# Rough scores of four heads for the last key block made inside attention, and the first head's shift made during the last keys

## The chip, the cores and the metric

The kernel runs on all 8 cores of one Trainium2 chip. Each core executes the same program on its own data, with no exchange between cores. The metric is the device time of the slowest core, in microseconds (us). Every core has five engines that run their own instruction streams in order and wait for one another through semaphores: TensorE (PE), VectorE (DVE), ScalarE (ACT), GpSimd (POOL) and SyncE (SP), which here issues the transfers.

## The reference, cut to what matters

One layer of a streaming encoder, sequence 2048, width 1024. One input projection feeds eight sliding-window heads and eight heads of forgetting attention; one output projection, then a gated MLP with a short convolution. The part that matters here is the forgetting attention: each logit carries a cumulative sum F of log forget gates, and the softmax is causal.

```python
def fox_mixer(q, k, v, log_f):
    F = jnp.cumsum(log_f.astype(jnp.float32), axis=1)
    Fk = F.transpose(0, 2, 1)
    ...
    def block(args):
        qi, Fi, i = args
        s = jnp.einsum("bqhd,bkhd->bhqk", qi, k).astype(jnp.float32) * (d ** -0.5)
        s = s + (Fi[..., :, None] - Fk[..., None, :])
        qpos = i * FOX_BLOCK + jnp.arange(FOX_BLOCK)
        s = jnp.where(kpos[None, :] <= qpos[:, None], s, -jnp.inf)
        p = jax.nn.softmax(s, axis=-1)
        return jnp.einsum("bhqk,bkhd->bqhd", p.astype(v.dtype), v)
```

The softmax needs a shift for each query that is near the maximum of its row. The kernel takes it from rough scores: one matmul per key tile with the rounded parts of keys and queries, plus the key's share of F, and the running maximum over all 16 key tiles of 128.

## The kernel before, in words

Each core owns two parts of 128 queries (with a halo of 2, so 260 columns). The program has three stages, written one after the other on every engine: `keys_and_values`, `forgetting_attention`, `output_and_mlp`.

**Stage 1, `keys_and_values`.** The sequence is taken in 8 blocks of 256 keys (order `BLOCKS`, the last one taken is block 0, tiles 0 and 1). For each block TensorE makes values and keys in 32 quarter steps of 6 to 9 matmuls. The table `STEPS` hangs small steps of other work on these quarters: window attention ("R", "T", "C", "S", "O", "D"), gates ("F"), norms ("B"), and "X", a rough score of one head and one key tile. An X step is one matmul on TensorE (`fox_rough`, L1211) into one of three PSUM banks (`ps_s`), which VectorE folds into the running maximum `fox_top` (`fox_maximum`, L1055). The X steps of the last block are placed one a quarter from `LAST - H + 1` on, so seven stand beside the last key matmuls and nine behind them. The keys of a block are copied and scaled by VectorE (L953), rounded by ScalarE into `k_hi` (L907), and the rest goes to `k_lo` (VectorE, L961). SyncE stores both parts (`store_k`, L713) for attention to load.

**Stage 2, `forgetting_attention`.** For each of 8 heads there are 6 groups of two units (`GROUPS`), 48 groups in all. TensorE makes the scores of a group (`score`, L1506 to L1511), ScalarE the exponentials (L1397), and the probabilities are split in two parts: a rounded one (by VectorE, L1430, for even groups and by ScalarE, L1387, for odd ones) and the rest (VectorE, L1437, "low"). TensorE then weighs the values (`weigh`, L148 to L150 through `three_passes`), two groups behind the scores (`LAG = 2`). Groups are called 0 to 47 here: 0 to 5 are head 0, 6 to 11 head 1. VectorE works in pairs: at an even group it does low of the group before, then high and low of this one; at groups 2, 3 and 4 of a head it also inverts and divides the head before (L1445, L1449).

The shift of a head comes from `tops`: four transposes of `fox_top` on TensorE (L1483, L1485) into one PSUM bank `ps_t`, a maximum over keys (`column`, L1411) and a diagonal matrix (`diagonal`, L1421) on VectorE. The shift of head h+1 is made during head h; the one of head 0 is made ahead of group 0, after all X steps.

**What sets the order.** Each engine's program is written out by hand in a fixed order, and a wait stops all that is behind it on its engine. Before the first scores TensorE waits for the queries (`q_in[0]`, four transfers of L1324), the keys of head 0 (`k_in`), the PSUM banks of stage 1 and the shift. ScalarE waits ahead of the first exponential until all keys are stored, since the buffer `prob` lies where `k_hi` and `k_lo` lay. SyncE issues `first_loads` (keys, values and queries of heads 0 and 1) first and the last block's `store_k` behind them.

## Time and profile before

| | |
|---|---|
| median of the 2 runs shown | 668.16 us (660.1 and 676.23) |
| time of the profiled execution | 660.8 us |
| its span (slowest core, core 3) | 659.2 us |
| TensorE matmul busy | 606.3 us, 92% of the span |
| VectorE busy | 443.6 us, 67% |
| ScalarE busy | 298.8 us, 45% |
| chain that ended last | TensorE 79%, VectorE 7%, ScalarE 5%, DMA 4% |

The times are those of the slowest core. The span is from the first to the last instruction of a core. The busy share of an engine is a mean over all stages; what an engine waits for is read from the rows of a stretch, where the number in square brackets is the idle time ahead of an instruction and the arrow names the instruction that ended it.

### The profile page before, as it was taken

How to read it: one execution, taken by the hardware profiler on the slowest of the kernel's cores; microseconds unless marked ns; L12 is line 12 of the kernel's file. 1: busy time of each engine (PE TensorE's matmuls, PEld its weight loads, DVE VectorE, ACT ScalarE, POOL GpSimd, SP SyncE). 2: the span in 40 equal slices, each digit the busy share in tenths (PEclk: the TensorE clock that was granted, in tenths of full speed). 3: DMA queues.
4: the chain of work that ended last, by engine and by line, in shares of the span. 5: the costliest groups of instructions: out<-in, count | busy, mean ns of one | idle time of the engine just before them, and what ended most of it. 6: DMA issues, size and time to landing. Idle time of an engine off the chain costs nothing.

```text
span 659.2 us, 15210 instructions; the slowest of 8 cores (649.6 to 659.2 us)
## 1 busy us (share of the span) xinstructions
PE 606.3 (92%) x4858; PEld 589.3 (89%) x4858; DVE 443.6 (67%) x867; ACT 298.8 (45%) x551; POOL 45.6 (7%) x113
## 2 busy tenths in 40 slices
PE   0999799999999999988799999998999999999991
PEld 0688699999999999987699999998999999999991
DVE  1777437546667477756567878558798777777754
ACT  3744222242332323211256777374676555665533
POOL 1000211011020310005000000000000000000000
PEclk9999799999999999999699999999999999999997
DMA  7758854555556362228799972272367555555302
GB/s 189 254 156 215 209 183 128 149 160 150 145 162 183 111 199 65 66 65 224 186 266 290 300 241 65 85 226 78 101 189 242 177 187 174 189 182 170 126 1 64
DMA packets 64245, 108.01 MB, mean 164 GB/s; under 512 B 5896, under 2 KB 44712, under 8 KB 62632
## 3 DMA queue, kind: packets, MB, share of 16 engines
q1 hardware_dynamic: 61416, 103.86, 53.1%
q10 hardware_dynamic: 2752, 3.18, 1.8%
q8 instruction: 42, 0.69, 0.4%
q14 instruction: 35, 0.29, 0.2%
HBM read 86.67 MB, written 20.35 MB: 162 GB/s over the span
## 4 chain that ended last, share of the span: by engine, by line
PE 79%; DVE 7%; ACT 5%; DMA 4%; issue 4%; DVEq 0%; ACTq 0%; SPq 0%
PE kv_v L1113 13%; PE mlp_units L150 5%; PE mlp_units L148 5%; PE mlp_units L149 5%; PE kv_k L148 5%; PE kv_k L150 4%; PE kv_k L149 4%; PE mlp_y L149 4%; PE mlp_y L148 4%; PE mlp_y L150 4%; PE fox_o L148 2%; PE kv_steps L1211 2%; PE fox_o L149 2%; PE fox_o L150 2%; PE fox_scores L1511 2%
## 5 line engine op out<-in xcount | busy, mean ns | idle before, releaser
L1113 PE MATMUL kv_v<-all_parts,attention_x_parts 128*128 128x256 f32 (+1 forms) x768 | 105.3, 288 | 2.0 <-DVE all_first_parts L972 2.0
L1113 PEld LDWEIGHTS kv_v<-all_parts,attention_x_parts 128*128 128x128 f32 x768 | 96.6, 188 | 2.6 <-issue 2.2
L148 PE MATMUL kv_k<-attention_x_parts,all_parts 128*128 128x256 f32 x256 | 76.0, 297 | 4.7 <-DVE all_parts L444 4.7
L1737 ACT ACTIVATE all_parts<-all_raw 128x1024 fp32r<-128x1024 f32 x56 | 59.4, 1064 | 35.7 <-PE mlp_units L150 17.3
L150 PE MATMUL kv_k<-attention_x_parts,all_parts 128*128 128x256 f32 x256 | 72.4, 283 | 0.0
L149 PE MATMUL kv_k<-attention_x_parts,all_parts 128*128 128x256 f32 x256 | 72.4, 283 | 0.0
L1813 DVE TENSOR_TENSOR all_parts<-all_raw,all_parts 128x1024 fp32r<-128x1024 f32 x56 | 68.4, 1222 | 0.8 <-ACT all_parts L1737 0.7
L1397 ACT ACTIVATE fox_prob<-fox_scores,attention_negF 128x260 f32<-128x260 f32 (+1 forms) x128 | 48.3, 424 | 41.3 <-PE fox_scores L1511 38.2
L1055 DVE SCALAR_TENSOR_TENSOR attention_fox_top<-kv_steps,kv_negF,attention_fox_top 128x260 f32<-128x260 f32 (+1 forms) x120 | 48.8, 412 | 24.7 <-PE kv_steps L1211 20.0
L148 PE MATMUL mlp_units<-mlp_h_hi,all_parts 128*128 128x260 f32 x192 | 54.1, 282 | 0.9 <-DVE mlp_h_lo L1847 0.9
L150 PE MATMUL mlp_units<-mlp_h_hi,all_parts 128*128 128x260 f32 x192 | 54.3, 283 | 0.0
L149 PE MATMUL mlp_units<-mlp_h_lo,all_parts 128*128 128x260 f32 x192 | 54.2, 282 | 0.0
L148 PEld LDWEIGHTS kv_k<-attention_x_parts,all_parts 128*128 128x128 f32 x256 | 49.1, 192 | 5.4 <-issue 5.2
L149 PEld LDWEIGHTS kv_k<-attention_x_parts,all_parts 128*128 128x128 f32 x256 | 49.2, 192 | 0.0
L150 PEld LDWEIGHTS kv_k<-attention_x_parts,all_parts 128*128 128x128 f32 x256 | 49.0, 191 | 0.0
L1437 DVE TENSOR_TENSOR fox_p_lo<-fox_prob,fox_p_hi 128x520 fp32r<-128x520 f32 x48 | 33.5, 698 | 20.3 <-ACT fox_p_hi L1387 14.9
L149 PE MATMUL mlp_y<-mlp_m_lo,all_parts 128*128 128x256 f32 x168 | 47.0, 280 | 0.0
L150 PE MATMUL mlp_y<-mlp_m_hi,all_parts 128*128 128x256 f32 x168 | 46.9, 279 | 0.0
L148 PE MATMUL mlp_y<-mlp_m_hi,all_parts 128*128 128x256 f32 x168 | 46.9, 279 | 0.0
L148 PE MATMUL kv_steps<-attention_x_parts,all_parts 128*128 128x260 f32 (+1 forms) x80 | 26.7, 334 | 21.2 <-DVE all_parts L386 21.2
L907 ACT ACTIVATE kv_k_hi<-all_raw 128x512 fp32r<-128x512 f32 x16 | 10.1, 633 | 72.2 <-DVE all_raw L953 70.3
L148 PE MATMUL fox_o<-fox_p_hi,all_parts 128*128 128x260 f32 (+1 forms) x128 | 37.6, 294 | 3.0 <-DVE fox_p_lo L1437 3.0
(270 smaller groups left out, 1739.0 us busy)
## 6 DMA issues: line engine op xcount, KB each, us to landing
all_raw<-w_a SPq DMA_DIRECT2D x22, 512.0 KB, 4.5
all_raw<-w_g SPq DMA_DIRECT2D x22, 512.0 KB, 4.8
all_raw<-w_down SPq DMA_DIRECT2D x22, 512.0 KB, 3.8
v_parts<-all_first_parts SPq DMA_DIRECT2D x32, 256.0 KB, 2.5
all_parts<-k_parts SPq DMA_DIRECT2D x8, 896.0 KB, 7.1
all_raw<-xT SPq DMA_DIRECT2D x6, 1024.0 KB, 5.2
all_raw<-x_rows SPq DMA_DIRECT2D x6, 1024.0 KB, 5.3
all_raw<-w_own SPq DMA_DIRECT2D x10, 512.0 KB, 11.4
```

Source lines behind the costliest of these rows:

```text
L148: nc.tensor.matmul(out, w_hi, x_hi, start=start, stop=False)
L149: nc.tensor.matmul(out, w_hi, x_lo, start=False, stop=False)
L150: return nc.tensor.matmul(out, w_lo, x_hi, start=False, stop=stop)
L907: nc.scalar.activation(k_hi[:, KEYS_AT[b], 2 * i:2 * i + 2], k_st[:, i], ACT.Copy).then_inc(k_hi_done, 1)
L1055: nc.vector.scalar_tensor_tensor(out, rough_scores, negF8[:, t, h:h + 1], out, ALU.add, ALU.max).then_inc(side_read, 1)
L1113: i = nc.tensor.matmul(ps_v[:, e, 0:cols.stop - cols.start], x[:, b % 2, k, t * P:(t + 1) * P], w[:, k, cols], start=first, stop=last)
L1211: i = nc.tensor.matmul(out[:, 0:Q - cols.start], k_hi[:, KEYS_AT[b], h // 2, t % TB * P:(t % TB + 1) * P], fox_q[:, h, cols], start=True, ...
L1397: i = nc.scalar.activation(prob[:, g % RING, at(u, offset, cols)], ps_s[:, u % BANKS, offset:offset + cols.stop - cols.start], ACT.Exp, sc ...
L1437: nc.vector.tensor_tensor(p_lo[:, g % RING], prob[:, g % RING], p_hi[:, g % RING].bitcast(F32), ALU.subtract).then_inc(lo_done, 1)
L1511: i = nc.tensor.matmul(scores, k_hl[h % KEYS][:, keys], q_ll[:, h, cols], start=False, stop=t not in NEAR_ENDS and last)
L1737: nc.scalar.activation(w_hi[n % PARTS], raw[:, n % RAWS], ACT.Copy).then_inc(w_hi_done, 1)
L1813: nc.vector.tensor_tensor(w_lo[n % PARTS], raw[:, n % RAWS], w_hi[n % PARTS].bitcast(F32), ALU.subtract).then_inc(w_lo_done, 1)
```

## The change

The X steps of the last key block for heads 4 to 7 (eight of them) are taken out of stage 1 and done as "late" steps in groups 2 to 5 of heads 0 and 1. Each is one matmul on TensorE into `ps_t` between the scores of the group and the weighing (L1260), and one maximum on VectorE at the end of its work for the group (L1272). As `ps_t` is one bank, each late matmul waits until VectorE has read the one before (`late_read`), and the first of each head until the transposed tops of the next head are read (`col_done`). The transposes of head 0 stand on TensorE four quarter steps before the end of the keys, its shift on VectorE three. The banks of the first scores are renumbered so that groups 0 and 1 use the value and key banks of stage 1. The buffers are laid out anew: ScalarE no longer waits for the last block's store, VectorE waits for its two halves ahead of low of groups 1 and 2. The queries `fox_q` and the keys `k_hi` become separate tiles.

```diff
+            if after < NB:
+                STEPS[after * CHUNKS * QUARTERS + (2 if b == 1 else 1) + 2 * n].append(("X", h, BLOCKS[b] * TB + t))
+            elif h < H // 2:
+                STEPS[LAST + 1 - H + n].append(("X", h, BLOCKS[b] * TB + t))
+    LATE_X = [(h, BLOCKS[-1] * TB + t) for h in range(H // 2, H) for t in range(TB)]
...
+            if s == LAST - 3:
+                dve.wait_ge(F_done, F_COUNT[place(REF)])
+                nc.vector.tensor_scalar(c["F_ref8"][:], acc[:, REF], 1.0 / SCALE, None, ALU.mult)
+                fox["first_shift"](dve)
...
-    return {"sync": sync, "gpsimd": gpsimd, "scalar": scalar, "vector": vector, "tensor": tensor,
+            if s == LAST - 4:
+                pe.wait_ge(side_read, TURN["X", 0, LATE_X[-1][1]] + 1)
+                fox["first_tops"](pe)
+
+    def late_rough(pe, n, out):
+
+        h, t = LATE_X[n]
+        pe.wait_ge(k_hi_done, 2 * NB)
+        if n:
+            pe.wait_ge(late_read, n)
+        nc.tensor.matmul(out, k_hi[KEYS_AT[-1]][:, h // 2, t % TB * P:(t % TB + 1) * P], queries_of(h)[:, 0:Q],
+                         start=True, stop=True).then_inc(late_done, 1)
+
+    def late_maximum(dve, n, rough_scores):
+
+        h, t = LATE_X[n]
+        out = c["fox_top"][:, h, 0:Q]
+        dve.wait_ge(F_done, F_COUNT[place(t)])
+        dve.wait_ge(side_read, X_OF[h][-1][0] + 1)
+        if n:
+            dve.wait_ge(late_read, n)
+        dve.wait_ge(late_done, n + 1)
+        nc.vector.scalar_tensor_tensor(out, rough_scores, negF8[:, t, h:h + 1], out, ALU.add, ALU.max).then_inc(late_read, 1)
...
+    LATE_AT = [(h, q) for h in range(2) for q in range(2, PER_HEAD)]
...
-    ps_s = m.ps("scores", [P, BANKS, 512])
+    ps_scores = m.ps("scores", [P, BANKS, 512])
+    BANK = (2, 3, 0, 1, 4)
+    bank = lambda u: ps_scores[:, BANK[u % BANKS]]
...
         kv["sums_done"](act)
-        for e in range(2):
-            kv["keys_stored"](act, e, NB)
         for g in range(NG):
+            if g == 1:
+                for e in range(2):
+                    kv["keys_stored"](act, e, NB - 1)
...
             if g >= RING:
                 dve.wait_ge(weighted, g - RING + 1)
+            if g in (1, 2):
+                kv["keys_stored"](dve, g - 1, NB)
...
-        dve.wait_ge(made, 2)
-        column(0)
-        diagonal(0)
...
             if h:
                 finish(h - 1, q)
+            if (h, q) in LATE_AT:
+                kv["late_maximum"](dve, LATE_AT.index((h, q)), ps_t[:, 0:Q])
             first_lows(dve, h, q)
...
                 elif u == 0:
+                    kv["value_banks_read"](pe)
+                elif u == 2:
                     kv["key_banks_read"](pe)
-                elif u == 2:
-                    kv["value_banks_read"](pe)
+                elif u == 4:
+                    kv["maxima_done"](pe)
...
-        kv["window_done"](pe)
-        kv["maxima_done"](pe)
-        tops(0)
         for g in range(NG + LAG):
             if g < NG:
                 h, q = divmod(g, PER_HEAD)
                 score(g)
                 if q == 0 and h + 1 < H:
-                    tops(h + 1)
+                    tops(pe, h + 1)
+                if (h, q) in LATE_AT:
+                    pe.wait_ge(col_done, h + 2)
+                    kv["late_rough"](pe, LATE_AT.index((h, q)), ps_t[:, 0:Q])
...
-    out_banks = [ps[:, 1], ps[:, 2], ps_y[:, 0], ps_y[:, 1], ps[:, 0], ps_y[:, 2], ps[:, 1], ps[:, 2]]
-    out_bank = lambda j: out_banks[j][:, 0:Q]
+    OUT_BANKS = (3, 0, 1, 4, 2, 5, 3, 0)
+    out_bank = lambda j: (ps[:, OUT_BANKS[j]] if OUT_BANKS[j] < US else ps_y[:, OUT_BANKS[j] - US])[:, 0:Q]
...
-        pe.wait_ge(mixed, 3)
+        pe.wait_ge(mixed, KD - 1)
```

TensorE at the seam of the stages, from the last key matmul on. Before (L1211 is the rough score, L1483 and L1485 the transposes of head 0, L1506 opens the first scores; the names behind "waits" are semaphores):

```order
L150 MATMUL kv_k<-attention_x_parts,all_parts 128x256
L1211 MATMUL kv_steps<-kv_fox_q,kv_k_hi 128x260 [waits kv_fox_q_in,kv_k_hi_done,kv_side_read] x11
L1483 MATMUL fox_tops<-all_ident,attention_fox_top 128x128 [waits kv_o_done,kv_side_read]
L1483 MATMUL fox_tops<-all_ident,attention_fox_top 128x128
L1485 MATMUL fox_tops<-all_ident,attention_fox_top 2x128 x2
L1506 MATMUL fox_scores<-fox_shift,fox_minus 128x260 [waits fox_q_in0,fox_k_in00,kv_k_copied,fox_shift_done]
```

And with the change:

```order
L150 MATMUL kv_k<-attention_x_parts,all_parts 128x256
L1226 MATMUL kv_steps<-kv_fox_q_last,kv_k_hi 128x260 [waits kv_fox_q_in,kv_k_hi_done,kv_side_read]
L1226 MATMUL kv_steps<-kv_fox_q,kv_k_hi_last 128x260 [waits kv_fox_q_in,kv_k_hi_done,kv_side_read] x2
L1567 MATMUL fox_scores<-fox_shift,fox_minus 128x260 [waits fox_q_in0,fox_k_in00,kv_v_lo_done,fox_shift_done]
```

Eight rough scores and the four transposes are gone from between the keys and the scores; the waits for queries and keys stay.

VectorE in groups 8 to 11 (head 1). Before:

```order
L1437 TENSOR_TENSOR fox_p_lo<-fox_prob,fox_p_hi 128x520 [waits fox_hi_by_act,fox_weighted]
L1430 CAST fox_p_hi<-fox_prob 128x520 [waits fox_exp_done,fox_weighted]
L1437 TENSOR_TENSOR fox_p_lo<-fox_prob,fox_p_hi 128x520 [waits fox_hi_done,fox_weighted]
L1445 RECIPROCAL fox_rec<-fox_o 64x130 [waits fox_weighted] x2
L1437 TENSOR_TENSOR fox_p_lo<-fox_prob,fox_p_hi 128x520 [waits fox_hi_by_act,fox_weighted]
L1430 CAST fox_p_hi<-fox_prob 128x520 [waits fox_exp_done,fox_weighted]
L1437 TENSOR_TENSOR fox_p_lo<-fox_prob,fox_p_hi 128x520 [waits fox_hi_done,fox_weighted]
L1449 TENSOR_TENSOR attention_oT<-fox_o,fox_rec 64x260 [waits fox_rec_done]
```

And with the change (L1272 is the late maximum; L1491, L1482, L1499 and L1503 are the old L1437, L1430, L1445 and L1449):

```order
L1491 TENSOR_TENSOR fox_p_lo<-fox_prob,fox_p_hi 128x520 [waits fox_hi_done,fox_weighted]
L1499 RECIPROCAL fox_rec<-fox_o 64x130 [waits fox_weighted]
L1272 SCALAR_TENSOR_TENSOR attention_fox_top<-fox_tops,kv_negF8,attention_fox_top 128x260 [waits kv_F_done,kv_side_read,kv_late_read,kv_late_done]
L1499 RECIPROCAL fox_rec<-fox_o 64x130 [waits fox_weighted]
L1272 SCALAR_TENSOR_TENSOR attention_fox_top<-fox_tops,kv_negF8,attention_fox_top 128x260 [waits kv_F_done,kv_side_read,kv_late_read,kv_late_done]
L1491 TENSOR_TENSOR fox_p_lo<-fox_prob,fox_p_hi 128x520 [waits fox_hi_by_act,fox_weighted]
L1482 CAST fox_p_hi<-fox_prob 128x520 [waits fox_exp_done,fox_weighted]
L1491 TENSOR_TENSOR fox_p_lo<-fox_prob,fox_p_hi 128x520 [waits fox_hi_done,fox_weighted]
L1503 TENSOR_TENSOR attention_oT<-fox_o,fox_rec 64x260 [waits fox_rec_done]
L1272 SCALAR_TENSOR_TENSOR attention_fox_top<-fox_tops,kv_negF8,attention_fox_top 128x260 [waits kv_F_done,kv_side_read,kv_late_read,kv_late_done] x2
```

A late maximum stands behind low of an even group (and behind the inversion or the division) and one ahead of low of the next odd group.

TensorE between the scores of group 9 and the weighing of group 7, with the change (before, L1511 was followed by L148 at once):

```order
L1572 MATMUL fox_scores<-fox_q_ll,all_parts 128x130
L1260 MATMUL fox_tops<-kv_fox_q_last,kv_k_hi_last 128x260 [waits fox_col_done,kv_k_hi_done,kv_late_read]
L148 MATMUL fox_o<-fox_p_hi,all_parts 128x260 [waits fox_lo_done]
L149 MATMUL fox_o<-fox_p_lo,all_parts 128x260
L150 MATMUL fox_o<-fox_p_hi,attention_x_parts 128x260
```

The late matmul and its wait for `late_read` stand ahead of the weighing, which itself waits only for low of two groups before.

## Rows read from the trace of the kernel before

**Rows 1.** View of all cores: span and mean granted TensorE clock.

```profile
core 0: 656.8 us, clock 0.974
core 3: 659.2 us, clock 0.978
```

**Rows 2.** Timeline, TensorE, core 3, 318 to 333 us: start, duration, instruction, idle before.

```profile
318.90 0.56 PE L1506 MATMUL fox_scores<-fox_shift,fox_minus 128*128 128x260 f32 x1 [1.70 <-DVE fox_shift L1422]
...
325.33 0.36 PE L148 MATMUL fox_o<-fox_p_hi,all_parts 128*128 128x260 f32 x1 [1.30 <-DVE fox_p_lo L1437]
...
328.37 0.53 PE L148 MATMUL fox_o<-fox_p_hi,all_parts 128*128 128x260 f32 x1
...
332.45 0.30 PE L148 MATMUL fox_o<-fox_p_hi,all_parts 128*128 128x130 f32 x1
```

**Rows 3.** Timeline, issues of SyncE, core 3, 300 to 333 us.

```profile
301.72 7.08 SPq L1324 DMA_DIRECT2D fox_q_hh<-q_parts  x2
308.86 1.20 SPq L1324 DMA_DIRECT2D fox_q_ll<-q_parts  x2
...
318.45 1.23 SPq L713 DMA_DIRECT2D k_parts<-kv_k_lo  x2
322.93 0.34 SPq L1309 DMA_DIRECT2D all_parts<-k_parts  x1
...
332.15 6.68 SPq L1317 DMA_DIRECT2D attention_x_parts<-v_parts  x1
```

**Rows 4.** View of line L1324, the two issues at 308.86 and 309.48 us.

```profile
DMA to landing us min/median/max: 3.8/4.3/4.7
```

**Rows 5.** View of line L713, the last store, issued at 319.1 us.

```profile
DMA to landing us min/median/max: 3.5/3.5/3.5
```

**Rows 6.** View of line L1317, the issue at 332.15 us (values of heads 2, 3).

```profile
DMA to landing us min/median/max: 14.1/14.1/14.1
```

**Rows 7.** Timeline, ScalarE, core 3, the first exponentials of attention.

```profile
322.74 1.96 ACT L1397 ACTIVATE fox_prob<-fox_scores,attention_negF 128x260 f32<-128x260 f32 x5 [12.02 <-PE fox_scores L1511]
```

**Rows 8.** Timeline, VectorE, core 3, 309 to 346 us: keys' copy, low 2, groups 8 to 10.

```profile
309.20 0.69 DVE L953 TENSOR_TENSOR all_raw<-kv_k,attention_inv_bc 128x512 f32<-128x512 f32 x1 [0.18 <-PE kv_k L150]
...
327.35 0.70 DVE L1437 TENSOR_TENSOR fox_p_lo<-fox_prob,fox_p_hi 128x520 fp32r<-128x520 f32 x1
...
340.83 0.70 DVE L1437 TENSOR_TENSOR fox_p_lo<-fox_prob,fox_p_hi 128x520 fp32r<-128x520 f32 x1 [0.17 <-DVE fox_p_hi L1430]
341.45 1.78 DVE L1445 RECIPROCAL fox_rec<-fox_o 64x130 f32<-64x130 f32 x2
343.44 0.70 DVE L1437 TENSOR_TENSOR fox_p_lo<-fox_prob,fox_p_hi 128x520 fp32r<-128x520 f32 x1 [0.21 <-ACT fox_p_hi L1387]
...
344.65 0.70 DVE L1437 TENSOR_TENSOR fox_p_lo<-fox_prob,fox_p_hi 128x520 fp32r<-128x520 f32 x1 [0.17 <-DVE fox_p_hi L1430]
345.39 0.43 DVE L1449 TENSOR_TENSOR attention_oT<-fox_o,fox_rec 64x260 f32<-64x260 f32 x1
```

**Rows 9.** Timeline, TensorE, core 3, 340 to 351 us: weighing of groups 7, 9, 12 and scores of group 10.

```profile
340.56 0.33 PE L148 MATMUL fox_o<-fox_p_hi,all_parts 128*128 128x260 f32 x1
...
341.33 0.28 PE L1508 MATMUL fox_scores<-fox_shift,fox_minus 128*128 128x260 f32 x1
341.45 0.23 PE L1510 MATMUL fox_scores<-fox_q_hh,all_parts 128*128 128x130 f32 x1
...
344.28 0.30 PE L148 MATMUL fox_o<-fox_p_hi,all_parts 128*128 128x130 f32 x1
...
350.55 0.33 PE L148 MATMUL fox_o<-fox_p_hi,all_parts 128*128 128x260 f32 x1
```

**Rows 10.** View by stretches, core 3: PE, PEld, DVE, ACT, POOL busy, then granted clock.

```profile
322.40:325.90 3.50, 1.84 (x14) 1.65 (x13) 2.00 (x5) 2.85 (x7) 0.00 (x0) 0.99 0.39 99
325.90:329.30 3.40, 3.40 (x18) 3.40 (x17) 2.04 (x5) 1.26 (x4) 0.00 (x0) 0.50 0.78 159
```

**Rows 11.** Page, costliest groups: busy us, mean ns of one, idle before.

```profile
L1055 DVE SCALAR_TENSOR_TENSOR attention_fox_top<-kv_steps,kv_negF,attention_fox_top 128x260 f32<-128x260 f32 (+1 forms) x120 | 48.8, 412 | 24.7 <-PE kv_steps L1211 20.0
```

More of the change, by code:

```diff
@@ L554, in keys_and_values @@
     AT = {"R": (0,), "T": (4,), "C": (8,), "S": (12,), "O": (18,), "D": (22, 23, 25)}
-    STEPS = [[] for _ in range(LAST + H + 1)]
+    STEPS = [[] for _ in range(LAST + 2)]
     for h in range(H):
@@ L1210, in fox_rough @@
             out = bank(TURN["X", h, t])
-            i = nc.tensor.matmul(out[:, 0:Q - cols.start], k_hi[:, KEYS_AT[b], h // 2, t % TB * P:(t % TB + 1) * P], fox_q[:, h, cols],
+            i = nc.tensor.matmul(out[:, 0:Q - cols.start], k_hi[KEYS_AT[b]][:, h // 2, t % TB * P:(t % TB + 1) * P], queries_of(h)[:, cols],
                                  start=True, stop=t not in NEAR_ENDS)
@@ L1234, in tensor @@
                     ONCE[kind](h)
-    return {"sync": sync, "gpsimd": gpsimd, "scalar": scalar, "vector": vector, "tensor": tensor,
+            if s == LAST - 4:
[17 more added lines that the diff above has]
+        nc.vector.scalar_tensor_tensor(out, rough_scores, negF8[:, t, h:h + 1], out, ALU.add, ALU.max).then_inc(late_read, 1)
+    assert all(t < HALF and t not in NEAR_ENDS for _, t in LATE_X)
+    return {"late_rough": late_rough, "late_maximum": late_maximum, "late_read": lambda engine, n: engine.wait_ge(late_read, n),
+            "LATE_X": len(LATE_X), "sync": sync, "gpsimd": gpsimd, "scalar": scalar, "vector": vector, "tensor": tensor,
             "window_done": lambda engine: engine.wait_ge(o_done, H),
@@ L1364, in sync, with first_made @@
                     load_values(sp, h // 2 + 2, e)
+    def first_made(pool):
+        kv["window_done"](pool)
+        nc.gpsimd.memset(minus[:].bitcast(F32), -1.0).then_inc(made, 1)
+        nc.gpsimd.memset(shift[:].bitcast(F32), 0.0).then_inc(made, 1)
     def gpsimd(pool):
@@ L1370, in edges @@
                 nc.gpsimd.memset(v_lo[i][:, :, first:first + HD].bitcast(F32), 0.0).then_inc(made, 1)
-        kv["window_done"](pool)
-        nc.gpsimd.memset(minus[:].bitcast(F32), -1.0).then_inc(made, 1)
-        nc.gpsimd.memset(shift[:].bitcast(F32), 0.0).then_inc(made, 1)
         kv["values_done"](pool)
@@ L1396, in scalar @@
                 act.wait_ge(scored, u + 1)
-                i = nc.scalar.activation(prob[:, g % RING, at(u, offset, cols)], ps_s[:, u % BANKS, offset:offset + cols.stop - cols.start],
+                i = nc.scalar.activation(prob[:, g % RING, at(u, offset, cols)], bank(u)[:, offset:offset + cols.stop - cols.start],
                                          ACT.Exp, scale=SCALE, bias=negF[:, t, h:h + 1])
@@ L1425, in high, with first_shift @@
+    def first_shift(dve):
+        dve.wait_ge(made, 2)
+        column(dve, 0)
+        diagonal(dve, 0)
+    def vector(dve, first_lows):
         def high(g):
@@ L1549, in forgetting_attention @@
             "head_done": lambda engine, h: engine.wait_ge(o_done, h + 1),
-            "bank_read": lambda engine, n: engine.wait_ge(exp_done, max(u for u in range(2 * NG) if u % BANKS == n) + 1)}
+            "bank_read": lambda engine, n: engine.wait_ge(exp_done, max(u for u in range(2 * NG) if BANK[u % BANKS] == n) + 1)}
 def output_and_mlp(nc, c, dram, R1, m, kv, fox):
```

123 lines of the change are left out of this document (67 added, 56 removed).

## The prediction, made before the changed kernel ran

> **What bounds the kernel now.** I read the view of all cores first: core 3 ends last, at 659.2, core 0 next at 656.8 [rows 1]; the slowest core is the one to follow. Then the page's busy shares: TensorE works 92% of the span, so any idle time taken from it counts in full and any added to it is lost in full, unless another wait hides it. Then the timelines of the seam between the stages. On TensorE the last key matmul ends about 309.2 (VectorE's copy of those keys starts at 309.20 [rows 8]) and the first score starts at 318.90 [rows 2], 9.7 us later, after nine rough scores, the transposes and several waits, the last one 1.70, for the shift. ScalarE is later still: scores are made from 318.90 on, but its first exponentials run at 322.74, five in a row [rows 7], because it waits for the stored keys. SyncE's row says the same: the last store is issued at 319.1 and takes 3.5 [rows 5], so it is in at 322.6, and the load behind that wait is issued at 322.93 [rows 3]. The seam therefore has two clocks: TensorE's own 9.7 us, and the queue of transfers, which no engine's work sets.
>
> **What the change takes away.** Eight rough scores, the transposes, the maxima behind them and the shift leave the seam. The transposes and the shift now lie beside the last keys. They are four small matmuls on TensorE and five small instructions on VectorE, at 0.43 each (as the division [rows 8]) 2.2 at most; that may push the end of the keys back by 0 to 2.2. I cost it at nothing, because two transfers are later anyway. The queries of head 0 are four issues of L1324; the last goes out at 309.48 (308.86 plus one half of the pair) and the slowest of the pair takes 4.7 [rows 3, 4], so the queries are there at 314.2. The first score thus moves from 318.90 to 314.2, 4.7 earlier, not 9.7. If that cover were gone, the 0 to 2.2 would be paid.
>
> Next, the stores. VectorE now waits for the last half of the keys ahead of low of group 2. The old path from the first score to low 2 took 8.45 (318.90 to 327.35 [rows 2, 8]) with ScalarE held until 322.74, and 4.6 from the first exponential on. Without the hold the new path from 314.2 lies between 314.2 + 1.0 + 4.6 = 319.8 and 314.2 + 8.45 = 322.65, so the store at 322.6 is the later one or as late. Low 2 goes from 327.35 to 322.65, 4.7 earlier, and this is the most that the seam gives on this core.
>
> **What the change adds.** Eight late matmuls at 0.12 (260 columns take from 341.33 to 341.45 [rows 9]), 1.0 in all, and eight maxima of 0.49 on VectorE (the 260-column form, its mean over both forms is 0.41 [rows 11]). The price is not in them but in the wait. The late matmul of a group stands ahead of the weighing on TensorE and waits for the maximum of the group before. At an odd group that maximum stands on VectorE behind low of the even group, and that low belongs to the scores TensorE has just made one group ago. Weighing itself asks only for low of two groups back. So at groups 3, 5, 9 and 11 the lag of two shrinks to one. I walk it on core 3 with 0.1 for a semaphore:
>
> 1. Group 3. Low 2 ends 322.65 + 0.70 = 323.35; maximum 0.49, semaphore 0.1, late matmul 0.12: weighing of group 1 starts at 324.05, against 328.37 [rows 2]. Gain 4.3.
> 2. Group 5. From a weighing to the next scores is 0.89 (340.56 to 341.45), from there to low of the group before 1.99 (343.44), from there to the end of low of this one 1.91 (345.35) [rows 8, 9]. With 0.49, 0.1 and 0.12 that is 5.5: weighing of group 3 at 329.55, against 332.45 [rows 2]. Gain 2.9.
> 3. Group 9. Low 8 starts 340.83 and ends 341.53, one of the two reciprocals (half of 1.78) to 342.35, maximum, semaphore, late matmul: weighing of group 7 at 343.05 instead of 340.56 [rows 8, 9]. Loss 2.5.
> 4. Group 11. As in step 2 with the division (0.35 beside its neighbours, 0.43 alone) between: 0.89 + 1.99 + 1.91 + 0.35 + 0.49 + 0.22 = 5.85, against 3.72 between the weighings of groups 7 and 9 (340.56 to 344.28 [rows 9]). Loss 2.1.
>
> Sum: −2.9 + 2.5 + 2.1 = +1.7. Each step has bounds. Below, the maximum may find VectorE free: then only the 1.0 of matmuls is paid, and the sum is −4.3 + 1.0 = −3.3. Above, each wait is longer by the other reciprocal or a late exponential, about 0.9 each for four: +5.3. I take the walk, since its rows are the same instructions in the same order.
>
> **The clock.** In 322.4 to 325.9 TensorE was busy 1.84 of 3.50, with one wait of 1.30 [rows 2]; in the next 3.4 us it was granted 0.50, its 1.2 GHz level, against 2.4 GHz [rows 10]. Such a stretch does 1.7 us of work in 3.4. The new waits are 1.6 to 2.5 each, longer than 1.30, and nothing else of the engine is idle there; at the start TensorE is idle from about 309.5 to 314.2. The old run also lost one such stretch in head 0. I add one stretch, less what falls into waits: +1.5, with 0 and +5.1 (three stretches at 1.7) as bounds.
>
> The bank numbers change only which bank is read when; the waits on them follow the same exponentials. The later `mixed` wait asks for what the sum of squares ahead of it has already needed. Both at nothing; were the second wrong, it would cost one ScalarE step of each output column, about 1 us.
>
> **Total**: 660.8 (the profiled execution's own time) + 1.7 + 1.5 = **664.0**. That execution stands beside the lower of the two runs shown, 660.1; a median that takes in one like 676.23 stands 8 higher than the sum.
>
> **A rule against a row.** The stores and the queries took 3.5 and 4.7 to land [rows 4, 5]. The Trainium skill, page "DMA: Bandwidth & Descriptors", section "Anatomy of one DMA — SWDGE (gpsimd) path", gives a fixed 2.0 us and the bytes at 436 GB/s, written for another issue path; for the 64 x 512 numbers of a store (128 KB) that is 2.3, and by it low 2 would start 1.2 earlier and the total would be 662.8. Here the rows contradict it.
>
> **The rivals.**
>
> *The waits are hidden (faster).* VectorE reaches the late maximum before TensorE needs it. For: VectorE is busy 67% of the span only, and it idles 0.17 to 0.21 before each low [rows 8]. Against: low 8 ends at 341.53 when TensorE is already at its weighing at 340.56 [rows 9]. It decides at the point where the maximum ends before 340.56. Result 660.8 − 3.3 = 657.5. The values of heads 2 and 3 land at 332.15 + 14.1 = 346.25 [rows 6] and are first used at 350.55 [rows 9], so a gain past 4.3 would stop there: 656.5 is the floor. Chance 16%.
>
> *The stores land sooner.* The query and store rows come from a loaded queue [rows 3]; if it is lighter, low 2 follows. One us sooner gives 663.0. The page's figure above is this case at 1.2. Chance 5%.
>
> *The clock (slower by more).* Each of the four waits leaves TensorE at 1.2 GHz for the stretch behind it. Three stretches beyond the sum's one give 660.8 + 1.7 + 1.5 + 5.1 = 669. Should TensorE stay at that level from the weighing of group 1 to that of group 12, the 22.2 us between them (328.37 to 350.55 [rows 2, 9]) would take twice as long and the waits of 6.0 (1.4, 2.5, 2.1) would vanish in them: 660.8 − 4.3 + 22.2 = 678.7, over 2% slower. The point from which it decides is a new wait before the clock is back from the one before it. For: rows 10. Against: between two of the waits TensorE works some 3 us without a pause. Chance 15% for about 669, 3% for 678.7.
>
> *The change does not move the start.* If the queries arrive later than the old start (they would need 4.7 more), the seam gains nothing and all waits are paid: 1.4 at group 5 (5.5 against 4.08 between the weighings of groups 1 and 3), 4.6 in head 1, 1.5 for the clock: 668.3. Chance 4%.
>
> The forecast has the remaining 57%.
>
> **Numbers.** Two per cent of the time, 13 us, is about what a measurement of this kernel can tell from no change. No case gains 13. The range reaches from the first rival's 657 to 671: the forecast's own is 661 to 667, the top takes in the clock's 669. Left out are the floor at 656.5, 678.7 and a median with one high run (664 + 8 = 672), together 2 in 10. Faster 0.03, within 0.91, slower 0.06, the last being the throttled case and a median of high runs.
>
> **What would show it.** Right: the first score on core 3 near 314 to 315, behind a wait for a transfer; the first exponential under 1 us behind it; idle time before L1260 of 1.5 to 2.5 at the second and fourth late matmul of each head, ended by L1272, and none at the others; VectorE waiting ahead of low 2 until the stores are in; from group 12 on the same pace as before; a clock of 0.50 in one or two stretches between 310 and 350. Wrong: no wait before L1260; or a start tied to the shift; or a tail after attention that differs by over 1 us, where I expect none.

## The result: 0.8% slower, inside the 2% and outside the interval

The changed kernel takes 666.9 us (median of 12 runs); the kernel before, in 11 runs beside it, takes 662.1. The ratio is 1.008, with a 95% interval of 1.006 to 1.011: within 2%, but slower. Unedited, it ran twice more beside experiments: 669.8 against 662.4 (1.013, 1.008 to 1.017) and 669.5 against 661.4 (1.011, 1.007 to 1.015). So the medians lie 5 to 8 us apart, where a loss of 3.2 was forecast from the 660.8 of the profiled execution (1.008 is 5.5 us of that). Executions over 1.5% above the fastest, such as the 676.23 in the 668.16 shown ahead (in most of them the cores of one die run longer at a lower clock), are left out of the ratios, the intervals and the medians by core. 662 is what the kernel before takes.

The view of all cores, of the profiled execution after (670.3 us), answers to [rows 1]:

```profile
core 0: 665.0 us, clock 0.976
...
core 3: 656.8 us, clock 0.978
...
core 7: 668.7 us, clock 0.969
die 0 (median of its cores): 661.5 us, clock 0.977
die 1 (median of its cores): 660.0 us, clock 0.977
```

Core 3, which ended last before, is now the fastest; core 7 sets the time, and it has the lowest clock. Both matter below.

**The seam on core 3.** TensorE's timeline after (start, duration, instruction, idle before it) answers to [rows 2]. The keys end at 305.1.

```profile
306.48 0.36 PE L1226 MATMUL kv_steps<-kv_fox_q,kv_k_hi_last 128*128 128x260 f32 x1 [1.14 <-DVE attention_fox_top L1068]
307.36 0.36 PE L1567 MATMUL fox_scores<-fox_shift,fox_minus 128*128 128x260 f32 x1 [0.53 <-DMA fox_q_ll<-q_parts]
...
312.75 0.36 PE L1260 MATMUL fox_tops<-kv_fox_q_last,kv_k_hi_last 128*128 128x260 f32 x1 [1.80 <-DVE fox_col_halo L1458]
...
334.28 0.41 PE L1260 MATMUL fox_tops<-kv_fox_q_last,kv_k_hi_last 128*128 128x260 f32 x1 [1.87 <-DVE attention_fox_top L1272]
...
341.58 0.36 PE L1260 MATMUL fox_tops<-kv_fox_q_last,kv_k_hi_last 128*128 128x260 f32 x1 [1.73 <-DVE attention_fox_top L1272]
```

The first score comes 2.3 us behind the keys, released by a transfer, and the weighing of group 1 comes 11.6 behind them. Before, the first score came 9.9 behind them on every core (the 9.7 in the prediction was counted from VectorE's copy). ScalarE no longer stands still for the stores, as it did in [rows 7], and VectorE waits for them ahead of low of group 2, as [rows 8] had to become:

```profile
309.65 1.96 ACT L1444 ACTIVATE fox_prob<-fox_scores,attention_negF 128x260 f32<-128x260 f32 x5 [1.89 <-DVE attention_negF L1108]
```

```profile
315.08 0.70 DVE L1491 TENSOR_TENSOR fox_p_lo<-fox_prob,fox_p_hi 128x520 fp32r<-128x520 f32 x1 [0.64 <-DMA k_parts<-kv_k_lo]
315.69 0.48 DVE L1272 SCALAR_TENSOR_TENSOR attention_fox_top<-fox_tops,kv_negF,attention_fox_top 128x260 f32<-128x260 f32 x1
```

The second row is the late maximum, behind low, that the matmul of group 3 waits for.

**The clock on core 7.** The view by stretches (PE, PEld, DVE, ACT, POOL busy, granted clock, DMA share, GB/s) answers to [rows 10]:

```profile
312.00:319.80 7.80, 4.10 (x29) 3.63 (x30) 6.03 (x16) 3.47 (x8) 3.20 (x4) 1.00 0.82 211
319.80:336.90 17.10, 15.61 (x73) 15.19 (x73) 5.90 (x11) 5.27 (x14) 0.00 (x0) 0.50 0.84 190
336.90:350.60 13.70, 9.61 (x81) 9.32 (x81) 9.21 (x19) 5.94 (x16) 0.00 (x0) 1.00 1.07 324
350.60:357.40 6.80, 6.80 (x33) 6.63 (x33) 2.23 (x5) 1.37 (x3) 0.00 (x0) 0.50 0.61 225
```

For 17.1 and again for 6.8 us TensorE was granted 1.2 GHz, and in those stretches it was nearly always busy: the clock is on the path there. The kernel before had 10.2 us at 1.2 GHz at the seam of every core, where TensorE waited anyway (core 3's first scores start 3.8 us before ScalarE reads them, [rows 2, 7]), and 3.4 more on three cores.

Cut into stretches, the medians over the eight cores of each profile (us) say where the time went. W1 is the weighing of group 1, and so on.

| | before | after | forecast |
|---|---|---|---|
| keys' end, from the last value matmul | 13.95 | 14.38 | 0 to 2.2 more |
| first score, from keys' end | 9.87 | 3.46 | 4.7 less (core 3) |
| W1, from keys' end | 16.85 | 13.19 | 4.3 less |
| W1 to W3 | 3.66 | 6.75 | 1.4 more |
| W3 to W7 | 8.11 | 10.74 | 2.5 more |
| W7 to W9 | 3.72 | 7.29 | 2.1 more |
| W9 to W12 | 6.26 | 6.19 | 0 |
| W12 to the end | 308.64 | 308.64 | 0 |

### The profile page after: what moved, and what is told of

Its sections match the earlier page's. It is cut to its first block, busy times and chain, and to the rows that moved or that the text cites. A ratio compares the mean times of both kernels' runs of the same rounds, so it can differ in the third digit from the quotient of the medians.

```text
span 668.7 us, 15229 instructions; the slowest of 8 cores (656.8 to 668.7 us)
## 1 busy us (share of the span) xinstructions
PE 612.5 (92%) x4858; PEld 596.8 (89%) x4858; DVE 443.4 (66%) x867; ACT 297.8 (45%) x551; POOL 44.9 (7%) x114
## 4 chain that ended last, share of the span: by engine, by line
PE 76%; DVE 6%; ACT 5%; DMA 5%; issue 4%; SPq 3%; DVEq 0%; ACTq 0%
PE kv_v L1128 13%; PE mlp_units L150 5%; PE mlp_units L149 5%; PE mlp_units L148 5%; PE kv_k L148 4%; PE kv_k L149 4%; PE kv_k L150 4%; PE mlp_y L149 4%; PE mlp_y L148 4%; PE mlp_y L150 4%; PE fox_o L148 2%; PE fox_o L149 2%; PE fox_o L150 2%; PE kv_steps L1226 2%; DMA q_parts<-own_out_hl 2%
## 5 line engine op out<-in xcount | busy, mean ns | idle before, releaser
L1128 PE MATMUL kv_v<-all_parts,attention_x_parts 128*128 128x256 f32 (+1 forms) x768 | 106.8, 290 | 2.0 <-DVE all_first_parts L985 2.0
L1128 PEld LDWEIGHTS kv_v<-all_parts,attention_x_parts 128*128 128x128 f32 x768 | 98.1, 191 | 2.6 <-issue 2.2
L148 PE MATMUL kv_k<-attention_x_parts,all_parts 128*128 128x256 f32 x256 | 76.1, 297 | 4.4 <-DVE all_parts L444 4.2
L1068 DVE SCALAR_TENSOR_TENSOR attention_fox_top<-kv_steps,kv_negF,attention_fox_top 128x260 f32<-128x260 f32 (+1 forms) x112 | 45.1, 406 | 26.1 <-PE kv_steps L1226 21.6
L148 PE MATMUL mlp_units<-mlp_h_hi,all_parts 128*128 128x260 f32 x192 | 54.2, 282 | 0.9 <-DVE mlp_h_lo L1907 0.9
L1491 DVE TENSOR_TENSOR fox_p_lo<-fox_prob,fox_p_hi 128x520 fp32r<-128x520 f32 x48 | 33.5, 698 | 30.4 <-ACT fox_p_hi L1433 22.9
L148 PEld LDWEIGHTS kv_k<-attention_x_parts,all_parts 128*128 128x128 f32 x256 | 49.0, 192 | 5.1 <-issue 4.9
L148 PE MATMUL mlp_y<-mlp_m_hi,all_parts 128*128 128x256 f32 x168 | 46.9, 279 | 0.0
L148 PE MATMUL kv_steps<-attention_x_parts,all_parts 128*128 128x260 f32 (+1 forms) x80 | 26.7, 334 | 21.7 <-DVE all_parts L386 21.6
L148 PE MATMUL fox_o<-fox_p_hi,all_parts 128*128 128x260 f32 (+1 forms) x128 | 39.2, 306 | 1.7 <-DVE fox_p_lo L1491 1.7
L149 PE MATMUL fox_o<-fox_p_lo,all_parts 128*128 128x260 f32 (+1 forms) x128 | 38.0, 297 | 0.0
```

The costliest lines, as they stand in the source:

```text
L148: nc.tensor.matmul(out, w_hi, x_hi, start=start, stop=False)
L149: nc.tensor.matmul(out, w_hi, x_lo, start=False, stop=False)
L1068: nc.vector.scalar_tensor_tensor(out, rough_scores, negF8[:, t, h:h + 1], out, ALU.add, ALU.max).then_inc(side_read, 1)
L1128: i = nc.tensor.matmul(ps_v[:, e, 0:cols.stop - cols.start], x[:, b % 2, k, t * P:(t + 1) * P], w[:, k, cols], start=first, stop=last)
L1491: nc.vector.tensor_tensor(p_lo[:, g % RING], prob[:, g % RING], p_hi[:, g % RING].bitcast(F32), ALU.subtract).then_inc(lo_done, 1)
```

## The experiments

Theory A: the late matmul of an odd group stands in TensorE's order ahead of the weighing and waits for the maximum of the group before; behind these waits the granted clock falls, while the engine is on the path. Rival W: the eight matmuls and maxima cost time wherever they stand. Rival P: an earlier start costs clock by itself, so nothing could have been won. Theory S: the last key stores hold the first groups.

The first four kernels (spread, none, early_max and fill) met a chip that was granted only 0.81 of full speed on half of its cores and 0.84 to 0.87 on the others from about 480 us on, where the kernel before takes 680.3; three of them were then run again beside the changed kernel, on a chip that held full speed. All ratios are to the kernel before on the same chip.

### The steps spread out: spread, spread_2

```diff
-    LATE_AT = [(h, q) for h in range(2) for q in range(2, PER_HEAD)]
+    LATE_AT = [(h, q) for h in range(4) for q in (3, 5)]
```

> Same work as the changed kernel, but one late step (rough matmul and maximum) in every second or fourth group of heads 0 to 3 (groups 3, 5, 9, 11, 15, 17, 21, 23) instead of eight steps in groups 2 to 5 and 8 to 11. Theory A (each second late matmul waits in TensorE's order for the maximum of the group before, 1.4 to 3.3 us in groups 3 or 5, 9 and 11, and the granted clock falls behind the waits): no such wait is left, the time from the end of the keys to the weighing of group 12 falls from 43.1 to about 35.5 us (38.6 before, less the 3.7 us of the earlier start, plus four matmuls and four maxima), and the whole is 2 to 3 us below the kernel before, about 659.5 us or a ratio of 0.995 to 0.997. Rival W (the eight matmuls and maxima themselves delay VectorE and TensorE, wherever they stand): as the changed kernel, a ratio near 1.008. Rival C (the clock falls because scores start early and the last key store then holds the first weighing): half of it stays, 1.003 to 1.005.

> The run spread again, now beside the changed kernel. Theory A (the in-order waits and the falls of the clock behind them make the loss): below the changed kernel by at least 5 us (0.8 points) whatever the chip, 0.996 to 0.999 of the kernel before. Rival P (the gain of the first four runs belongs to their chip; an earlier start costs falls of the clock wherever the late steps stand): 1.002 to 1.006 on a chip that holds full speed in attention.

Measured: 676.4 us, ratio 0.996 (0.994 to 0.999); again: 657.0 us, **0.994 (0.992 to 0.996)**. This is the best of all kernels tried, faster than both. The work is the same to the instruction, so W is out; the start is as early as in the changed kernel, so P is out. From the keys' end to W12 the median core takes 35.5 us (expected 35.5). A new limit shows at W12 on core 3: the values of heads 2 and 3, whose landing the prediction's first rival took for the floor of any gain at the start.

```profile
346.08 0.36 PE L148 MATMUL fox_o<-fox_p_hi,all_parts 128*128 128x260 f32 x1 [1.29 <-DMA attention_x_parts<-v_parts]
```

Core 3's timeline shows the late matmul of group 3 with nothing before it, and 0.41 of idle time behind it, for the remainder that the stores hold:

```profile
320.33 0.33 PE L1260 MATMUL fox_tops<-kv_fox_q_last,kv_k_hi_last 128*128 128x260 f32 x1
321.07 0.36 PE L148 MATMUL fox_o<-fox_p_hi,all_parts 128*128 128x260 f32 x1 [0.41 <-DVE fox_p_lo L1491]
```

### One instruction moved on VectorE: early_max, early_max_2

```diff
                 low(g - 1)
+                if (h, q) in LATE_AT:
+                    kv["late_maximum"](dve, LATE_AT.index((h, q)), ps_t[:, 0:Q])
             high(g)
             low(g)
...
-            if (h, q) in LATE_AT:
+            if g % 2 and (h, q) in LATE_AT:
```

> The changed kernel with one thing moved: in the even groups the late maximum stands on VectorE ahead of the group's rounding and remainder (high, low) instead of behind them; number and groups of the late steps are as they were. Theory A: the matmul of the next group finds its maximum read, so the waits of 1.4 to 3.3 us in groups 3, 5, 9 and 11 fall below 0.5 us each, keys end to the weighing of group 12 comes to 36 to 37.5 us, and the whole to 660 to 661.5 us, ratio 0.997 to 0.999. Rival W (work, not order): within 1 us of the changed kernel, ratio near 1.008. A third outcome, remainders late by the 0.4 us of the maximum in each even group: 1.000 to 1.002.

> The run early_max again beside the changed kernel. Theory A: 4 to 7 us below it, 0.996 to 1.001 of the kernel before. Rival P: 1.002 to 1.008.

Measured: 676.7 us, 0.995 (0.992 to 0.998); again: 658.2 us, **0.996 (0.994 to 0.999)**. Same groups, same steps: only the even groups' maximum stands two instructions earlier. VectorE's timeline of core 3, group 8:

```profile
331.94 0.70 DVE L1491 TENSOR_TENSOR fox_p_lo<-fox_prob,fox_p_hi 128x520 fp32r<-128x520 f32 x1 [0.65 <-ACT fox_p_hi L1433]
332.56 0.48 DVE L1272 SCALAR_TENSOR_TENSOR attention_fox_top<-fox_tops,kv_negF,attention_fox_top 128x260 f32<-128x260 f32 x1
332.95 0.42 DVE L1482 CAST fox_p_hi<-fox_prob 128x520 fp32r<-128x520 f32 x1
333.55 0.70 DVE L1491 TENSOR_TENSOR fox_p_lo<-fox_prob,fox_p_hi 128x520 fp32r<-128x520 f32 x1 [0.17 <-DVE fox_p_hi L1482]
```

The maximum now runs ahead of high and low. TensorE's idle time before its late matmuls (view of L1260, core 3: us, number of waits, by what ended them) is 1.1 in all, in the first fence below; in the changed kernel, in the second, it was 5.7 on the same core.

```profile
  DVE attention_fox_top L1272: 1.1, 2
```

```profile
  DVE attention_fox_top L1272: 3.9, 3
  DVE fox_col_halo L1458: 1.8, 1
```

Not every wait is gone: over the eight cores the sum is 1.0 to 3.6 us (median 2.8), against 4.4 to 7.6 (median 5.8) in the changed kernel beside it. Each was expected to fall below 0.5, and one of 2.25 is left on core 6, in group 3. From the keys' end to W12 the median core takes 35.3 us, where 36 to 37.5 were expected. The second time the kernel came out some 10 us below the changed one (ratio 0.996 against 1.011), where 4 to 7 were expected. The order on VectorE is the cause of the loss, and it costs more than the waits that it makes.

### The waits filled, not shortened: fill, fill_2

```diff
+FILL, FILL_COLS = 13, 252
...
+        if n % 2:
+            for _ in range(FILL):
+                nc.tensor.matmul(c["fill"][n // 4], k_hi[KEYS_AT[-1]][:, h // 2, t % TB * P:(t % TB + 1) * P], queries_of(h)[:, 0:FILL_COLS],
+                                 start=False, stop=False)
         if n:
             pe.wait_ge(late_read, n)
...
+    c["fill"] = [ps_o[:, i, Q:Q + FILL_COLS] for i in range(2)]
```

> The changed kernel with 13 more matmuls of 252 columns into unused columns ahead of each late matmul that waits (groups 3, 5, 9, 11), 1.5 us of work at the 0.115 us a step that the 260-column ones take at 2.4 GHz: TensorE is busy where it stood still. It splits the loss in two. If the falls of the granted clock behind the waits cost 2 to 3 of the 5.5 us: the stretches at 1.2 GHz in heads 0 and 1 get shorter and the whole falls to 663.5 to 665.5 us, ratio 1.002 to 1.005. If the waits alone cost it: as the changed kernel or up to 1.5 us more where a wait is shorter than the added work, ratio 1.008 to 1.011.

> The run fill again beside the changed kernel. Its difference to the changed kernel on the same chip is the part of the falls of the granted clock alone, since its waits are filled and not shortened. If the clock's part is about half of the loss: 2 to 4 us below the changed kernel. If none: 0 to 1.5 us above it.

Measured: 682.1 us, 1.003 (1.000 to 1.005); again: 662.6 us, **1.003 (1.001 to 1.004)**. That is some 6 us below the changed kernel on the same chip (1.011), where 2 to 4 were expected, although 52 matmuls, about 6 us of work at 0.114 to 0.121 each, were added. VectorE gives the maxima no sooner; what changed is the clock. Nine of the first thirteen on core 3 (they still run at 1.2 GHz, in a fall that began at 313.2 behind the wait of 1.72 in group 2, which is not filled), and the idle time left before the late matmuls on core 0:

```profile
315.48 1.79 PE L1261 MATMUL fox_o<-kv_fox_q_last,kv_k_hi_last 128*128 128x252 f32 x9
```

```profile
  DVE attention_fox_top L1277: 1.1, 3
```

One stretch for all, 315 to 355 us on core 7: of the changed kernel first, then of fill_2, early_max_2 and spread_2 (granted clock in the last column but two).

```profile
315.00:355.00 40.00, 32.99 (x197) 31.94 (x197) 18.73 (x39) 14.74 (x39) 0.20 (x1) 0.73 0.94 260
```

```profile
315.00:355.00 40.00, 38.24 (x309) 37.28 (x308) 22.65 (x46) 19.16 (x49) 0.00 (x0) 0.96 0.91 254
```

```profile
315.00:355.00 40.00, 37.65 (x318) 36.81 (x316) 27.37 (x54) 22.00 (x57) 0.00 (x0) 1.00 0.91 247
```

```profile
315.00:355.00 40.00, 36.74 (x296) 35.96 (x294) 25.53 (x50) 22.07 (x57) 0.00 (x0) 0.95 0.94 254
```

The changed kernel gets 197 matmuls through in these 40 us, the others 296 to 318; of the 309 in fill_2 the 52 added ones compute nothing. Core 7 is the worst core of that profile: its other cores did 220 to 255, at a granted clock of 0.78 to 0.88, and over the eight cores the medians of the clock are 0.84 in the changed kernel (0.87 in its profile beside fill_2) and 0.96 in each of the other three. Between 300 and 372 us no core of fill_2 spent more than 6.8 us at 1.2 GHz; in the changed kernel it was 10.2 to 23.9, and 3.4 to 17.1 in the profile beside fill_2.

From W1 to W12 all eight cores of fill_2 take 28.2 us, which is what the walk of the prediction gives at full speed (5.5, 10.6 and 5.85 for its steps, and the 6.3 from W9 to W12 in [rows 9]). The median cores of the changed kernel's three profiles take 31.0, 30.5 and 31.1, the worst one 37.1, and the kernel before 21.8. So the waits, with the eight matmuls in them, add 6.4 us on every core, and the falls of the clock 2.3 to 2.9 more on the median core and up to 8.9 on the worst. By the time of the whole kernel the falls are some 6 us here, or 4 against the 1.008 of the first measurement.

A wait alone does not decide it. Core 2 of after_3 had five of them, 7.5 us in all, as long as on the other cores, and was granted full speed from the one in group 3 on (view of L1260, then the stretch):

```profile
  DVE attention_fox_top L1272: 6.6, 4
  DVE fox_col_halo L1458: 0.9, 1
```

```profile
316.00:355.00 39.00, 32.43 (x272) 31.44 (x271) 23.56 (x45) 19.47 (x52) 0.00 (x0) 1.00 0.97 262
```

What makes the difference between the cores stays open.

### The changed kernel again: after_again, after_3

> The changed kernel once more, unedited, beside the next three: it is their yardstick on the same chip, since the granted clock of the later stages differs between chips (0.93 in the runs of spread, none, early_max and fill, 0.97 in the first). Expected: a ratio of 1.006 to 1.010 again, and 42 to 44 us from the end of the keys to the weighing of group 12. If it comes to 1.002 or less, the falls of the earlier four runs prove less than they seem.

> The changed kernel unedited, as the yardstick for the next three on one chip. The runs so far fell on two chips: one held 2.4 GHz to the end of attention (changed kernel 1.013, spread late steps with the stores first 1.002), the other was granted 0.81 of full speed from 480 us on (spread 0.996, early maximum 0.995, fill 1.003, with no run of the changed kernel beside them). Expected: 1.007 to 1.014 on either chip.

Measured: 669.8 us, 1.013 (1.008 to 1.017), above the expected 1.010, with 43.4 us from the keys' end to W12 (expected 42 to 44); 669.5 us, 1.011 (1.007 to 1.015), as expected. The executions listed core by core add a second reading (medians over those beside after_3, us):

| | time | median core | slowest above the median core |
|---|---|---|---|
| before | 661.2 | 655.2 | 4.3 |
| changed | 668.7 | 659.6 | 7.2 |
| fill_2 | 662.5 | 657.8 | 3.1 |
| early_max_2 | 658.0 | 653.9 | 3.9 |
| spread_2 | 657.0 | 651.6 | 3.7 |

A typical core loses 4.4 us by the change here; the rest of the 7.5, about 3, is that the slowest of eight stands further out. That rest is not firm: the 7.2 rests on three executions, the four of after_again give 7.3, but the ten of the first measurement give 4.2, no more than the kernel before. There the median core takes 661.3, against 655.2 of the kernel before in the two later measurements, so the typical core carries the whole loss. The slowest core was 0, 0, 2 and 6 in the four executions of after_again and 1, 4 and 2 in the three of after_3, each time a core with a low mean clock (0.968 to 0.976): it is another one from execution to execution.

### No late steps at all: none

```diff
-            if (h, q) in LATE_AT:
-                kv["late_maximum"](dve, LATE_AT.index((h, q)), ps_t[:, 0:Q])
...
-        if h > 1:
-            kv["late_read"](pe, sum(at < (h - 1, 0) for at in LATE_AT))
...
-                if (h, q) in LATE_AT:
-                    pe.wait_ge(col_done, h + 2)
-                    kv["late_rough"](pe, LATE_AT.index((h, q)), ps_t[:, 0:Q])
```

> The changed kernel without the eight late matmuls and late maxima: heads 4 to 7 never take the last key block's rough scores into their shift (that part of the computation is left out). Theory A: only the earlier start is left. Keys end to the weighing of group 12: about 35 us; the whole about 2.5 to 3.5 us below the kernel before, ratio 0.995 or 0.996. Rival C (the loss comes from the seam's new order, not from the late steps): no better than the kernel before, ratio 1.000 to 1.005. Beside the run with the steps spread it prices the steps: A says that the two differ by less than 1.5 us.

Measured: 677.2 us, 0.996 (0.994 to 0.998), against 0.996 for spread beside it: the steps themselves, well placed, cost nothing that can be seen (the intervals are about 1.6 us wide to each side), as theory A expected, and the seam's new order is a gain, not a loss. One expectation missed: from the keys' end to W12 the median core took 37.0 us, not 35; its first score came 5.0 behind the keys (3.1 in spread), and the weighing of group 12 waited for the values of heads 2 and 3, 1.35 on core 2.

### The first shift back behind the keys: seam_shift

```diff
-            if s == LAST - 3:
+            if s == LAST + 1:
...
-            if s == LAST - 4:
+            if s == LAST + 1:
```

> The changed kernel with the first head's transposes and shift put back behind the last key step, as in the kernel before; the late steps stay in groups 2 to 5 and 8 to 11. Theory (the queries' landing 3 us behind the keys' end gates the first score, and the key stores gate the first remainders): four transposes, two reductions and two products end about 3 to 4 us behind the keys' end, so the first score comes 0.5 to 1.5 us later, the weighing of group 1 within 0.5 us of the changed kernel's, and the whole within 1 us of it (ratio 1.007 to 1.010). Rival (the early shift is what brings the start forward): weighing of group 1 later by 1.5 us or more, ratio 1.011 or more.

Measured: 666.5 us, 1.008 (1.005 to 1.011), beside 1.013 (1.008 to 1.017) for the changed kernel; the intervals overlap. The first score comes 4.65 us behind the keys (3.10 in the changed kernel beside it), and it is the shift that releases it, as TensorE's timeline of core 2 shows:

```profile
307.91 0.56 PE L1567 MATMUL fox_scores<-fox_shift,fox_minus 128*128 128x260 f32 x1 [3.63 <-DVE fox_shift L1468]
```

W1 moves from 12.25 to 13.24 us behind the keys' end, 1.0 where 0.5 was expected, and the total shows no loss. Of the start's gain the early shift has about 1 us of 4.6. The rest belongs to the absent rough scores, ScalarE's dropped wait for the stores and the new banks together; no run parts them.

### The stores ahead of head 1's loads: stores, spread_stores

```diff
         load_queries(sp, 0, slice(0, 1), q_in[0])
-        load_queries(sp, 1, slice(0, 1), q_in[1])
-        load_keys(sp, 1, 0)
...
     def sync(sp):
+        load_queries(sp, 1, slice(0, 1), q_in[1])
+        load_keys(sp, 1, 0)
         for e in range(2):
             kv["keys_stored"](sp, e, NB)
```

> The changed kernel with SyncE's order at the seam altered: the last key block's eight stores are issued right behind head 0's queries, and head 1's queries and first keys (3.4 us of issuing in the trace) behind them. Theory S (the first remainders wait for the last key stores, so W1, the weighing of group 1, hangs on them): the stores land 2.5 to 3.4 us sooner, W1 comes 1.5 to 2.5 us sooner, the waits at the late matmuls stay, and the whole is 1 to 2 us below the changed kernel (ratio to before 1.004 to 1.006). Rival: the queries, or the shared transfers, gate the first groups; the whole stays at 1.008.

> The late steps spread over heads 0 to 3 as in the run spread, and the order of SyncE's issues of the run stores. Theory A with theory S: both gains add, 0.9962 less 1 to 2 us in 665, a ratio of 0.993 to 0.995. If the order of the stores is worth nothing: 0.996 again.

Measured: stores 669.3 us, 1.012 (1.010 to 1.015), no better than the changed kernel; spread_stores 663.1 us, 1.002 (1.000 to 1.004), where 0.993 to 0.995 was expected and 0.994 measured without the reordering on the same chip. Theory S is half right: W1 comes 11.2 us behind the keys' end in stores, against 12.3 in the changed kernel, and 9.8 in spread_stores, against 11.0 in spread_2: 1.1 and 1.2 sooner, where 1.5 to 2.5 were expected. But a new wait follows. TensorE on core 2 of spread_stores, first score of group 5:

```profile
325.00 0.56 PE L1567 MATMUL fox_scores<-fox_shift,fox_minus 128*128 128x260 f32 x1 [4.82 <-DMA all_parts<-k_parts]
```

and SyncE's issues there:

```profile
307.63 1.27 SPq L722 DMA_DIRECT2D k_parts<-kv_k_lo  x2
311.95 1.22 SPq L722 DMA_DIRECT2D k_parts<-kv_k_hi_last  x2
...
319.38 1.18 SPq L1353 DMA_DIRECT2D all_parts<-k_parts  x2
```

From 308.9 to 311.95 SyncE stood still for the second half of the keys. The issues of head 1 that I had moved out of the way had been filling that pause. Now they stand behind the stores and behind SyncE's wait for the stores to land (L770, 2.2 us, which the expectation left out), right ahead of the load of head 0's last keys, the second of the pair at 319.38. That load goes out at 320.2, 12.1 us behind the keys' end, against 10.4 on core 2 of spread_2, and takes 4.5 us to land, behind head 1's loads, against 2.4 there. It was needed at 320.2 and ends 4.8 us late. The clock then falls again: 13.6 us at 1.2 GHz on this core, up to 20.5 on others.

## Why the prediction was off by its size

- **The start (first score −4.7, W1 −4.3): right in its cause, and for W1 near in size.** The first score is released by the queries' transfer, and low of group 2 waits for the stores. W1 of the median core comes 3.7, 4.6 and 4.9 us sooner in the three profiles. The first score itself moved by 6.4 (7.6 on core 3) and not by 4.7, since the queries landed sooner behind the keys than [rows 4] said; this gained nothing, as the stores hold what follows. Core 3 was no typical core to sum on: its W1 came 19.4 us behind the keys before, against a median of 16.9, and moved by 7.8. The first exponential of core 3 comes 2.3 us behind the first score, not under 1, since it waits for `negF` (L1108), without a price.
- **The walk (+1.7): right at full speed.** Where a core of after_3 kept 2.4 GHz behind W1, W1 to W3 took 5.40 (walk: 5.5), W3 to W7 10.50 (8.1 + 2.5 = 10.6), W7 to W9 6.08 (5.85), and with the waits filled every core does so. Cores 2 and 6 of after_3 took 39.7 and 40.0 from the keys' end to W12, where the median core before took 38.6: +1.1 and +1.4. In head 1 the waits before L1260 stand at the second and fourth late matmul, as forecast, and in head 0 at the second on seven cores of eight; at the fourth of head 0 five of the eight cores of the first profile had none, where the clock was low from W1 on and TensorE came late itself. Not foreseen is the one at group 2, 1.8 on core 3, for the column maxima of head 1 (L1458). It falls into the time in which the stores are still awaited, but 1.3 us behind it, at 314.0, the clock of core 3 fell for 10.2 us.
- **The clock (+1.5): the step that failed.** I added one stretch of 1.7, less what falls into waits, and put the chance of several at 15%. The profiles show 10.2 to 23.9 us at 1.2 GHz per core in two cases and 3.4 to 17.1 in the third, mostly on the path, so the medians W1 to W3 and W7 to W9 are 6.75 and 7.29 instead of 5.4 and 6.1. From W1 to W12 the median core pays 2.3 to 2.9 us for it, the worst 8.9. The rival at 669, which is this case, was closer than the forecast in all three measurements.
- **The sum.** On the median core of the first profile the terms are +0.4 (keys' end), −3.7 (W1), +6.4 (the waits from W1 to W12; the walk has 6.0 on its base of core 3) and +2.8 (the clock), about 6 in all, where the forecast had 0, −4.3, +6.0 and +1.5, 3.2 in all. The measured loss was 5.5. So the clock is the largest single miss, and the smaller ones point the same way.
- **The slowest of eight.** I summed on core 3 and took that core's sum for the kernel's. In the two later measurements the slowest core stood 7.2 and 7.3 us above the median core instead of 4.3, about 3 us that have no row in a single core's timeline; in the ten executions of the first it stood 4.2 above. Whether the change widens the spread stays open.
- **The signs.** The waits are a loss of 1.1 to 1.4 net of the start, as forecast. Without them the early start is worth about 4 us of the kernel's time and 3.6 of the median core's (spread_2), near the 3.3 of the first rival. Beside the 668.16 shown ahead the forecast of 664.0 would read as a gain; it was meant, from 660.8, as a loss, and a loss was measured.
- **Bank numbers, `mixed`, tail: right.** W12 to the end is 308.64 in both. The keys' end moved by 0.43, which the prediction allowed for (0 to 2.2) and put at nothing. The transposes beside the last keys are its price: in seam_shift, where they stand behind the keys, the same stretch takes 13.92, against 13.95 before and 14.38 with the change.
- **The count at the seam.** The prediction speaks of nine rough scores behind the last key matmul; the order before shows eleven, and three are left. No term rests on it.
- **Rule and row.** The last stores of core 3 landed in 2.7 to 3.1 us, five issues of the queries in 3.3 at the least and 4.2 in the median. The median of all 64 stores of this line on core 3 is 2.5:

```profile
DMA to landing us min/median/max: 2.4/2.5/7.0
```

By these rows the 3.5 taken in the prediction [rows 5] was high for the changed kernel. The Trainium skill, page "DMA: Bandwidth & Descriptors", section "Anatomy of one DMA — SWDGE (gpsimd) path", gives 2.0 us fixed and the bytes at 436 GB/s, by which 2.3 is the estimate for 128 KB. The median store agrees with it within 0.2 and the last ones took 0.4 to 0.8 more; by that estimate the summed time would have been 1.2 us less, the wrong way.

- **The number.** 664.0 against 666.9 (and 669.8, 669.5): inside 657 to 671, by 3 to 6 us too low.

## What to carry to other kernels

When a step is put in front of work on the engine that bounds the kernel, look not only at its own duration but at what its in-order wait asks for on the other engine: here one 0.5 us maximum placed two instructions earlier turned a loss of 5 to 8 us into a gain of 2 to 3. Price a wait on TensorE twice, once as idle time and once as the clock behind it; the first was the same on every core here, the second ranged from nothing to 8.9 us. And before transfers are moved out of a queue's way, see whether they were filling a pause of that queue.

## What the runs showed of the hardware that I had not expected

- Matmuls that compute nothing made the kernel faster: 52 of them, about 6 us of work, ahead of four waits took about 6 us off the time of the changed kernel beside it, by keeping the clock at 2.4 GHz (median over the cores of the granted clock from 315 to 355 us: 0.96 instead of 0.87).
- Behind waits of 1 to 3.5 us the granted clock fell to 1.2 GHz for 3.4 to 17.1 us at a time, but not behind all of them: two cores of after_3 went through the four waits from group 3 on, 0.8 to 2.1 us each, at full speed. The cores on which it happened changed from one execution to the next.
- One of the chips was granted 0.81 of full speed on cores 0 to 3 from about 480 us to the end, and 0.84 to 0.87 on average on the others, and the kernel before took 680 us there instead of 662. The ratios of the repeated kernels agreed to 0.002 all the same (0.996 and 0.994, 0.995 and 0.996, 1.003 twice).
